# Expert weights loaded in 8 KB runs a partition, and a scatter that waits for the one before the last, in a hybrid retention / latent attention / mixture-of-experts kernel

## The chip, the cores and the metric

One core of one Trainium2 chip runs the whole program. The metric is the device time of one execution in microseconds (us). The engines are TensorE (PE, with PEld for its weight loads), VectorE (DVE), ScalarE (ACT), GpSimd (POOL) and SyncE (SP), which here only issues DMAs. Sixteen DMA engines move data between DRAM and SBUF, and serve all queues.

## The reference, cut to what matters

Two layers over 512 latent and 256 context tokens of 1024 features. Layer 0 mixes tokens by retention, layer 1 by latent attention; a mixture of experts follows each. The change lies in the mixture of experts and in the norm ahead of it:

```python
def moe_ffn(h, router_w, router_bias, w_gu, w_down, sh_gu, sh_down):
    s = sigmoid(h @ router_w)                 # 64 experts, 8 picked for each token
    ...
    gu = ragged_dot(h[tok], w_gu, sizes)      # w_gu: 64 x 1024 x 512, tokens sorted by expert
    g, u = split(gu, 2)
    y = ragged_dot(silu(g) * u, w_down, sizes)   # w_down: 64 x 256 x 1024
    routed = einsum('nkd,nk->nd', y, w)       # y put back in token order
    gs, us = split(h @ sh_gu, 2)
    return routed + (silu(gs) * us) @ sh_down
```

Here h is `modulate(rmsnorm(x), shift, scale)`. All is float32. Layer 0 routes 768 tokens (6144 picks), layer 1 only the 512 latent ones (4096 picks).

## The kernel before, in words

The program is a chain of stages, each a block with its own queues. The stages that the change touches are, once a layer:

- `norm_modulate(..., which=3)`: the norm. For each tile of 128 tokens DVE computes `h` in two instructions (lines 271 and 275), SP stores the tile in `h_dram` (line 227), PE transposes it in eight 128x128 pieces and ACT copies the result to `hT`. Layer 0 has six tiles, layer 1 four.
- `route`: router logits, the choice of experts, the shared expert, and a table that says for each block of 128 picks which rows of `h_dram` it takes and to which rows of `y_dram` it writes. Each expert has its own blocks; a block that isn't full has row numbers out of range, which are skipped.
- `experts`: a loop over the blocks (76 in layer 0, 68 in layer 1 with these inputs). For block b of expert e, SP loads three pieces of 1 MB (1,048,576 bytes): two halves of the gate/up weights (`raw_gu`, line 1120) and the down weights (`raw_down`, line 1126). POOL gathers 128 rows of h (`rows`, line 1153). ACT rounds each weight piece to the fast matmul type (`gu_hi` line 1257, `down_hi` line 1261), DVE makes the rest (`gu_lo` line 1315, `down_lo` line 1319), and PE multiplies in three passes, high by high, high by low, low by high. ACT copies the result out (`y`, line 1281), and POOL scatters it to `y_dram` (line 1165).
- `combine`: for each token the eight rows of `y_dram` are read back and summed (`picked`, line 1388), 16 KB in a row for each partition.

Weights are double buffered: `raw_gu[:, j, s]` for block parity j and half s, `raw_down[:, j]`. SP reloads a piece as soon as DVE has made the low part from it (`gu_ready`, `down_ready`). So the load for block b+2 starts when the split of block b has ended.

On PE one turn of the loop is: transposes of the gathered rows of block b+2 (line 1197), transposes of the product of block b (line 1214, which wait for DVE's `prod`, line 1327), 24 gate/up matmuls of block b+1, and 12 down matmuls of block b. On DVE and ACT the order is fixed by hand too: `prod` of block b+1 stands between the two gate/up splits of block b+2.

POOL works through pairs gather(b+4), scatter(b). A scatter first waits for `y_out`, then raises `y_left` (which lets ACT overwrite the buffer of `y`), then copies its row numbers (`to_row`, line 1161) and waits for `y_ready`:

```python
def scatter(i, j, first=False):
    b = 2 * i + j
    if not first:
        pool.wait_ge(y_out, 16 * b)
        pool.sem_inc(y_left, 1)
```

So scatter b starts only when scatter b-1 has landed.

How features lie on partitions: `"e (s k p) n -> e s p k n"` gives partition p the rows s*512 + k*128 + p, four rows of 512 floats (2 KB each) that stand 256 KB apart in DRAM; for the down weights two rows of 4 KB. The transposes of h and of the product cut them into pieces of 128 neighbouring columns, which fits this.

Of the kernel before, what the change touches and what calls it, by code (L numbers as in the profile page):

```python
# [180 lines left out]

def norm_modulate(k, ident, layer, which, norm_w, mod_dram, tiles, x_sb, hT, hT_lo=None, x_dram=None, h_dram=None, prefetch=()):

# [8 lines left out]
    with ExitStack() as ctx:  # L192
# [7 lines left out]
        rinv = k.sb(ctx, "rinv", [P, T])  # L200
        h = k.sb(ctx, "h", [P, 2, D])
        turned = k.ps(ctx, "turned", [P, 2, D])
        x_in, scale_in, shift_in = [k.sem("ctx_in"), k.sem("x_in")], k.sem("scale_in"), k.sem("shift_in")
# [44 lines left out]
        @block.vector  # L248
        def _(dve):
            def split(i):  # L250
                dve.wait_ge(hT_ready, i + 1)
                at = slice(i * P, (i + 1) * P)
                dve.tensor_tensor(hT_lo[:, :, at], turned[:, i % 2].rearrange("p (k m) -> p k m", k=KD), hT[:, :, at].bitcast(F32),
                                  ALU.subtract).then_inc(lo_ready, 1)

            dve.wait_ge(scale_in, 16 * (1 + len(streams)))
            for s in streams:
                dve.scalar_tensor_tensor(scale[:, s], scale[:, s], 1.0, gain[:], ALU.add, ALU.mult).then_inc(scale_ready, 1)
            dve.wait_ge(squares, n)
            dve.tensor_scalar(mse[:, t0:T], ms[:, t0:T], 1.0 / D, EPS, ALU.mult, ALU.add).then_inc(ms_ready, 1)  # L260
            dve.wait_ge(root_ready, 1)
            dve.reciprocal(rinv[:, t0:T], root[:, t0:T]).then_inc(rinv_ready, 1)
            dve.wait_ge(rinv_ready, 1)
            dve.wait_ge(scale_ready, len(streams))
            for i, t in enumerate(tiles):
                s = int(t >= TC)
                if i >= 2:
                    dve.wait_ge(h_turned, i - 1)
                    if h_dram is not None:
                        dve.wait_ge(h_out[i % 2], 16 * (i // 2))  # L270
                dve.scalar_tensor_tensor(h[:, i % 2], x_sb[:, t], rinv[:, t:t + 1], scale[:, s], ALU.mult, ALU.mult).then_inc(scaled, 1)
                dve.wait_ge(scaled, i + 1)
                if i == 0:
                    dve.wait_ge(shift_in, 16 * len(streams))
                dve.tensor_tensor(h[:, i % 2], h[:, i % 2], shift[:, s], ALU.add).then_inc(h_ready, 1)
                if hT_lo is not None and i:
                    split(i - 1)
            if hT_lo is not None:
                split(n - 1)
# [500 lines left out]
def route(k, ident, layer, hT, x_sb, tiles, book, mod_dram, rw, bias, lower):  # L780
# [18 lines left out]
    with ExitStack() as ctx:  # L799
# [57 lines left out]
        def _(sp):  # L857
            sp.dma_start(w_gu[:], a["sh_w_gu"][layer].rearrange("(k p) n -> p k n", p=P)).then_inc(gu_in, 16)
            sp.wait_ge(made, 1)
# [30 lines left out]
        def _(pe):  # L890
# [11 lines left out]

            pe.wait_ge(gu_in, 16)
            gate_up(0)
# [144 lines left out]
def experts(k, ident, layer, book, h_dram, y_dram):  # L1049
# [9 lines left out]
    with ExitStack() as ctx:  # L1059
# [32 lines left out]
        rows_in = [k.sem("rows_in0"), k.sem("rows_in1")]  # L1092
        y_out, y_left = k.sem("y_out"), k.sem("y_left")
        passed, cleared = k.sem("passed"), k.sem("cleared")
# [4 lines left out]
        block = ctx.enter_context(nc.Block())  # L1099
        gu_w = a["exp_w_gu"][layer].rearrange("e (s k p) n -> e s p k n", s=2, p=P)  # L1100
        down_w = a["exp_w_down"][layer].rearrange("e (k p) n -> e p k n", p=P)

# [39 lines left out]
        def _(pool):  # L1142
# [13 lines left out]
            def scatter(i, j, first=False):  # L1156
                b = 2 * i + j
                if not first:
                    pool.wait_ge(y_out, 16 * b)
                    pool.sem_inc(y_left, 1)  # L1160
# [4 lines left out]
                pool.indirect_dma_start(y_dram, bass.IndirectOffsetOnAxis(ap=to_row[:, j:j + 1], axis=0), y[:, j], None,  # L1165
                                        bounds_check=book.picks - 1, oob_is_err=False).then_inc(y_out, 16)

# [7 lines left out]
            for j in range(2):  # L1175
                gather(2, j)
                scatter(0, j, first=(j == 0))
            with pool.Fori(1, before_last) as i:
# [6 lines left out]
            pool.wait_ge(y_out, 16 * 2 * (last + 1))  # L1185
            pool.sem_inc(passed, 1)
# [121 lines left out]
        def _(dve):  # L1308
# [128 lines left out]
def expert_layer(k, ident, layer, x_sb, tiles, mod_dram, y_dram, out=None):  # L1437
    nc = k.nc
    n = len(tiles)
    with ExitStack() as ctx:  # L1440
        book = Book(k, ctx, str(layer), n)
        h_dram = nc.dram_tensor(f"h_{layer}", [n * P, D], F32).ap()
        with ExitStack() as normed:
# [3 lines left out]
            lower = k.sb(normed, "lower", [P, NG, NG])  # L1447
            loads = ((rw[:], k.a["router_w"][layer].rearrange("(k p) e -> p k e", p=P)),
                     (bias[:], k.a["router_bias"][layer].partition_broadcast(P)),
                     (lower[:], k.c["lower"].rearrange("p (g f) -> p g f", g=NG)))  # L1450
            norm_modulate(k, ident, layer, 3, k.a["norm_ffn"][layer], mod_dram, tiles, x_sb=x_sb, hT=hT, h_dram=h_dram, prefetch=loads)
            route(k, ident, layer, hT, x_sb, tiles, book, mod_dram, rw, bias, lower)
# [619 lines left out]
```

## Time and profile before

| | |
|---|---|
| median of 3 runs | 3632.31 us (3631.7 to 3634.09) |
| the profiled execution | 3631.86 us |
| its span (first to last instruction) | 3630.1 us |
| `experts`, first weight load to last scatter landed, layer 0 | 1326.7 to about 2141 us |
| the same, layer 1 | about 2841 to 3569 us |

The two `experts` stages are together some 1540 us, over 40% of the span. The profile lists, for each stretch of time, how busy each engine was, how busy the 16 DMA engines were on average (DMA share, 1.00 is all of the time) and what they moved. A DMA packet is one contiguous piece as an engine moves it.

### The profile page before, as it was taken

Reading aid. Unit: us, or ns where it says so; the run is one execution under the profiler, and the core shown is the slowest. Engines: PE = TensorE matmul, PEld = TensorE weight load, DVE = VectorE, ACT = ScalarE, POOL = GpSimd, SP = SyncE. Lnnn points to the kernel's source line nnn. Section 1 sums busy time; section 2 is a strip of 40 time slices with the busy share of each in tenths; the row PEclk is TensorE's granted clock in tenths of the full one; section 3 lists DMA queues with packets and bytes.
Section 4 is the critical chain, followed back from the end, with each engine's and each line's share of the span. In section 5 each row is a group of like instructions: output and inputs, shape, how many; then the busy total and the mean of one; then the engine's idle time right before and its main releaser. Section 6 shows DMA issues by size and latency. Waiting matters only on the chain. (4 is left out here: it accounts for less than half of the span.)

```text
span 3630.1 us, 43794 instructions
## 1 busy us (share of the span) xinstructions
PE 3020.1 (83%) x15207; PEld 2288.0 (63%) x15207; DVE 2062.6 (57%) x2149; ACT 1659.4 (46%) x1764; POOL 892.3 (25%) x754
## 2 busy tenths in 40 slices
PE   6869999999979759999999941878878599999992
PEld 2269696978858538777777731434445487777771
DVE  6641323232233448888888866242234588888886
ACT  5432222222220228777777731113321487777781
POOL 0000000000000154544555510022301344445550
PEclk9979999999989779999999975889987799999996
DMA  8732021111041339999999974100012699999995
GB/s 312 253 136 71 30 70 42 49 46 53 18 174 46 115 133 368 372 354 369 374 366 363 373 284 194 50 5 0 0 52 86 239 373 348 346 357 353 345 349 233
DMA packets 325066, 735.22 MB, mean 203 GB/s; under 512 B 37014, under 2 KB 74600, under 8 KB 321256
## 3 DMA queue, kind: packets, MB, share of 16 engines
q1 hardware_dynamic: 276764, 641.42, 49.5%
q0 software_dynamic: 44032, 84.06, 6.2%
q10 hardware_dynamic: 4176, 8.39, 0.6%
q8 instruction: 71, 1.16, 0.1%
q14 instruction: 23, 0.19, 0.0%
HBM read 711.32 MB, written 89.52 MB: 221 GB/s over the span
## 5 line engine op out<-in xcount | busy, mean ns | idle before, releaser
L1315 DVE TENSOR_TENSOR gu_lo<-raw_gu,gu_hi 128x2048 fp32r<-128x2048 f32 x288 | 659.9, 2292 | 197.6 <-ACT gu_hi L1257 195.4
L1257 ACT ACTIVATE gu_hi<-raw_gu 128x2048 fp32r<-128x2048 f32 x288 | 551.6, 1916 | 338.7 <-DMA raw_gu<-in_exp_w_gu 338.3
L80 PE MATMUL bank<-gu_hi,xT_hi 128*128 128x512 f32 x1152 | 473.4, 411 | 23.6 <-DVE gu_lo L1315 23.0
L82 PE MATMUL bank<-gu_hi,xT_lo 128*128 128x512 f32 x1152 | 456.5, 396 | 0.0
L81 PE MATMUL bank<-gu_lo,xT_hi 128*128 128x512 f32 x1152 | 455.6, 396 | 0.0
L80 PE MATMUL bank<-w_hi,hT_hi 128*128 128x256 f32 x1536 | 438.0, 285 | 16.6 <-issue 9.4
L82 PE MATMUL bank<-w_hi,hT_lo 128*128 128x256 f32 x1536 | 433.8, 282 | 0.0
L81 PE MATMUL bank<-w_lo,hT_hi 128*128 128x256 f32 x1536 | 430.8, 280 | 0.0
L1319 DVE TENSOR_TENSOR down_lo<-raw_down,down_hi 128x2048 fp32r<-128x2048 f32 x144 | 330.2, 2293 | 45.3 <-ACT down_hi L1261 36.2
L870 POOL MEMSET nowhere<- 128x224 uint32 (+1 forms) x2 | 0.5, 271 | 1345.9 <-POOLq L192 1345.9
L1153 POOL DMA_INDIRECT rows<-h,from_row x144 | 285.7, 1984 | 122.5 <-POOL from_row L1150 122.5
L80 PEld LDWEIGHTS bank<-w_hi,hT_hi 128*128 128x128 f32 x1536 | 292.3, 190 | 17.9 <-issue 10.3
L81 PEld LDWEIGHTS bank<-w_lo,hT_hi 128*128 128x128 f32 x1536 | 292.4, 190 | 0.0
L82 PEld LDWEIGHTS bank<-w_hi,hT_lo 128*128 128x128 f32 x1536 | 291.7, 190 | 0.0
L1261 ACT ACTIVATE down_hi<-raw_down 128x2048 fp32r<-128x2048 f32 x144 | 276.9, 1923 | 10.1 <-DMA raw_down<-in_exp_w_down 9.0
L80 PEld LDWEIGHTS bank<-gu_hi,xT_hi 128*128 128x128 f32 x1152 | 218.4, 190 | 87.5 <-DVE gu_lo L1315 45.0
L82 PEld LDWEIGHTS bank<-gu_hi,xT_lo 128*128 128x128 f32 x1152 | 218.0, 189 | 50.5
L81 PEld LDWEIGHTS bank<-gu_lo,xT_hi 128*128 128x128 f32 x1152 | 218.6, 190 | 42.3
L1165 POOL DMA_INDIRECT y<-y,to_row x144 | 177.8, 1235 | 235.3 <-ACT y L1281 135.9
L1161 POOL COPY to_row<-row_of 128x1 uint32 (+1 forms) x144 | 130.8, 909 | 412.9 <-DMA y<-y,to_row 412.8
L80 PE MATMUL bank<-down_hi,prodT_hi 128*128 128x512 f32 x576 | 226.4, 393 | 3.3 <-DVE prodT_lo L1331 3.3
L565 DVE TENSOR_TENSOR w_lo<-w,w_hi 128x2048 fp32r<-128x2048 f32 x28 | 64.1, 2293 | 288.6 <-ACT w_hi L483 288.6
(270 smaller groups left out, 5394.0 us busy)
## 6 DMA issues: line engine op xcount, KB each, us to landing
raw_gu<-in_exp_w_gu SPq DMA_DIRECT2D x288, 1024.0 KB, 15.9
raw_down<-in_exp_w_down SPq DMA_DIRECT2D x144, 1024.0 KB, 15.8
ring<-in_ada_w SPq DMA_DIRECT2D x24, 2048.0 KB, 10.5
picked<-y SPq DMA_DIRECT2D x20, 2048.0 KB, 15.2
w<-in_ret_w_in SPq DMA_DIRECT2D x32, 1024.0 KB, 5.8
raw_wo<-in_ret_w_o SPq DMA_DIRECT2D x8, 1024.0 KB, 5.4
raw_oT<-oT SPq DMA_DIRECT2D x4, 1536.0 KB, 8.0
h<-h SPq DMA_DIRECT2D x10, 512.0 KB, 2.6
```

What stands on the lines that cost most here:

```text
L80: pe.matmul(out, hi, w_hi, start=first, stop=False)
L81: pe.matmul(out, hi, w_lo, start=False, stop=False)
L82: return pe.matmul(out, lo, w_hi, start=False, stop=final)
L565: dve.tensor_tensor(w_lo[:, slot], raw[:, slot], w_hi[:, slot].bitcast(F32), ALU.subtract).then_inc(w_ready, 2)
L870: pool.memset(nowhere[:], NOWHERE).then_inc(made, 1)
L1153: pool.indirect_dma_start(rows[:, j], None, h_dram, bass.IndirectOffsetOnAxis(ap=from_row[:, j:j + 1], axis=0), bounds_check=h_dram.shape[ ...
L1161: pool.tensor_copy(to_row[:, j:j + 1], row_of[:, 1, bass.ds(b, 1)]).then_inc(to_ready, 1)
L1165: pool.indirect_dma_start(y_dram, bass.IndirectOffsetOnAxis(ap=to_row[:, j:j + 1], axis=0), y[:, j], None, bounds_check=book.picks - 1, oo ...
L1257: act.activation(gu_hi[:, j, s * HK:(s + 1) * HK], raw_gu[:, j, s], ACT.Copy).then_inc(gu_hi_ready[s], 1)
L1261: act.activation(down_hi[:, j], raw_down[:, j], ACT.Copy).then_inc(down_hi_ready, 1)
L1315: dve.tensor_tensor(gu_lo[:, j, at], raw_gu[:, j, s], gu_hi[:, j, at].bitcast(F32), ALU.subtract).then_inc(gu_ready[s], 1)
L1319: dve.tensor_tensor(down_lo[:, j], raw_down[:, j], down_hi[:, j].bitcast(F32), ALU.subtract).then_inc(down_ready, 1)
```

## The change

Partition p now takes neighbouring rows of each weight matrix: `(s p k)` in place of `(s k p)`, `(p k)` in place of `(k p)`. So the four 2 KB rows of a gate/up half, and the two 4 KB rows of the down weights, are one run of 8 KB. To match it, the columns of h and of the product are written in another order, so that the 128 columns that PE transposes in one piece belong to one k. The stored `h_dram` has the same order. The router's weights and the shared expert's gate/up weights are laid the same way, each in two DMAs. In the norm the first DVE instruction now writes a tile of its own (`scaled_x`), and DVE waits for the second to end before it goes on. Besides this the semaphore `y_out` is split by block parity, so that scatter b waits for scatter b-2 and not for b-1.

```diff
@@ norm_modulate
+                plain = scaled_x[:] if by_row else h[:, i % 2]
+                dve.scalar_tensor_tensor(plain, x_sb[:, t], rinv[:, t:t + 1], scale[:, s], ALU.mult, ALU.mult).then_inc(scaled, 1)
...
-                dve.tensor_tensor(h[:, i % 2], h[:, i % 2], shift[:, s], ALU.add).then_inc(h_ready, 1)
+                if by_row:
+                    dve.tensor_tensor(h[:, i % 2].rearrange("q (s k p) -> q s p k", s=2, p=P), plain.rearrange("q (s p k) -> q s p k", s=2, p=P),
+                                      shift[:, s].rearrange("q (s p k) -> q s p k", s=2, p=P), ALU.add).then_inc(h_ready, 1)
...
+                if by_row:
+                    dve.wait_ge(h_ready, i + 1)
@@ route
-            sp.dma_start(w_gu[:], a["sh_w_gu"][layer].rearrange("(k p) n -> p k n", p=P)).then_inc(gu_in, 16)
+            for s in range(2):
+                sp.dma_start(w_gu[:, s * KD // 2:(s + 1) * KD // 2], a["sh_w_gu"][layer].rearrange("(s p k) n -> s p k n", s=2, p=P)[s]).then_inc(gu_in, 16)
@@ experts
-        gu_w = a["exp_w_gu"][layer].rearrange("e (s k p) n -> e s p k n", s=2, p=P)
-        down_w = a["exp_w_down"][layer].rearrange("e (k p) n -> e p k n", p=P)
+        gu_w = a["exp_w_gu"][layer].rearrange("e (s p k) n -> e s p k n", s=2, p=P)
+        down_w = a["exp_w_down"][layer].rearrange("e (p k) n -> e p k n", p=P)
@@ experts, scatter
-                    pool.wait_ge(y_out, 16 * b)
+                    pool.wait_ge(y_out[j], 16 * i)
                     pool.sem_inc(y_left, 1)
...
-                                        bounds_check=book.picks - 1, oob_is_err=False).then_inc(y_out, 16)
+                                        bounds_check=book.picks - 1, oob_is_err=False).then_inc(y_out[j], 16)
...
-                scatter(0, j, first=(j == 0))
+                scatter(0, j, first=True)
@@ experts, multiply
-                dve.tensor_tensor(prod[:], act_g[:], gu_ps[j][:, FF:2 * FF], ALU.mult).then_inc(prod_ready, 1)
+                dve.tensor_tensor(prod[:].rearrange("q (k p) -> q p k", p=P), act_g[:].rearrange("q (p k) -> q p k", p=P),
+                                  gu_ps[j][:, FF:2 * FF].rearrange("q (p k) -> q p k", p=P), ALU.mult).then_inc(prod_ready, 1)
```

What this does to SP's queue in the loop of `experts` of layer 0 (ISA rows are register work, partly with the waits). First before:

```order
134 L1120 ISA [waits gu_ready0_255]
135 L1120 DMA raw_gu<-in_exp_w_gu 128x4x512
136 L1120 ISA [waits gu_ready1_256]
137 L1120 DMA raw_gu<-in_exp_w_gu 128x4x512
138 L1126 ISA [waits down_ready_258]
139 L1126 DMA raw_down<-in_exp_w_down 128x2x1024
```

And the same place in the changed kernel, whose lines stand nine further down:

```order
134 L1129 ISA [waits gu_ready0_256]
135 L1129 DMA raw_gu<-in_exp_w_gu 128x2048
136 L1129 ISA [waits gu_ready1_257]
137 L1129 DMA raw_gu<-in_exp_w_gu 128x2048
138 L1135 ISA [waits down_ready_259]
139 L1135 DMA raw_down<-in_exp_w_down 128x2048
```

Nothing moves in this queue; each load has become one run of 2048 floats for each partition.

POOL's queue at the step from the opening of `experts` into its loop (`to_row` and `from_row` are row numbers). First before:

```order
35 L1150 COPY from_row<-row_of 128x1 [waits turned_271]
36 L1153 DMA rows<-h,from_row 128x1024 [waits from_ready_263]
37 L1161 COPY to_row<-row_of 128x1 [waits y_out_267]
38 L1165 DMA y<-y,to_row 6144x1024 [waits to_ready_264,y_ready_281]
39 L1178 UNCONDITIONAL_BRANCH
40 L1178 ISA
41 L1150 ISA [waits turned_271]
42 L1150 COPY from_row<-row_of 128x1
43 L1151 REGISTER_ALU
44 L1153 DMA rows<-h,from_row 128x1024 [waits from_ready_263]
45 L1159 ISA
46 L1161 ISA [waits y_out_267]
```

And in the changed kernel:

```order
35 L1159 COPY from_row<-row_of 128x1 [waits turned_273]
36 L1162 DMA rows<-h,from_row 128x1024 [waits from_ready_264]
37 L1170 COPY to_row<-row_of 128x1
38 L1174 DMA y<-y,to_row 6144x1024 [waits to_ready_265,y_ready_283]
39 L1187 UNCONDITIONAL_BRANCH
40 L1187 ISA
41 L1159 ISA [waits turned_273]
42 L1159 COPY from_row<-row_of 128x1
43 L1160 REGISTER_ALU
44 L1162 DMA rows<-h,from_row 128x1024 [waits from_ready_264]
45 L1168 REGISTER_ALU
46 L1170 ISA [waits y_out0_268]
```

The order of the queue is the same. Scatter 1 has lost its wait, and each later one waits for the semaphore of its own parity.

## Rows read from the trace of the kernel before

**Rows 1.** The page's first line.

```profile
span 3630.1 us, 43794 instructions
```

**Rows 2.** Windows: each engine's busy us (x instructions), TensorE clock, DMA share, GB/s.

```profile
1365.21:1421.25 56.04, 56.04 (x278) 46.83 (x277) 51.56 (x37) 48.17 (x42) 26.36 (x23) 1.00 1.02 369
1421.25:2110.75 689.50, 638.28 (x3043) 511.88 (x3042) 571.77 (x396) 530.74 (x462) 357.81 (x262) 1.00 1.01 367
2880.73:2966.22 85.49, 85.49 (x416) 70.34 (x415) 78.02 (x55) 72.48 (x63) 38.26 (x35) 1.00 1.00 360
2966.22:3530.23 564.01, 526.06 (x2486) 419.31 (x2485) 467.60 (x325) 434.36 (x379) 276.28 (x215) 1.00 0.99 351
```

**Rows 3.** Windows, tile y alone: ACT's copies, then POOL's scatters (x count).

```profile
1421.25:2110.75 689.50, 0.00 (x0) 0.00 (x0) 0.00 (x0) 66.58 (x66) 77.25 (x66) 1.00 1.01 367
2966.22:3530.23 564.01, 0.00 (x0) 0.00 (x0) 0.00 (x0) 54.41 (x55) 74.20 (x54) 1.00 0.99 351
```

**Rows 4.** Waits, 1421.25 to 2110.75: us in total, times, longest us.

```profile
POOL to_row L1161 <- DMA y<-y,to_row: 178.8, 65, 4.7
ACT gu_hi L1257 <- DMA raw_gu<-in_exp_w_gu: 153.9, 131, 2.9
DVE gu_lo L1315 <- ACT gu_hi L1257: 99.4, 112, 2.4
...
PE bank L1214 <- DVE prod L1327: 41.7, 52, 1.7
```

**Rows 5.** DMA, 1421.25 to 2110.75: packets, MB, share; and landing.

```profile
q1 hardware_dynamic: 87830, 207.92, 83.5%
q0 software_dynamic: 18989, 45.30, 17.1%
...
raw_gu<-in_exp_w_gu SPq DMA_DIRECT2D x131, 1024.0 KB, 16.1
```

**Rows 6.** DMA, 2966.22 to 3530.23: packets, MB, share of 16 engines.

```profile
q1 hardware_dynamic: 72067, 170.73, 85.9%
q0 software_dynamic: 15337, 26.97, 12.8%
```

**Rows 7.** DMA, 13.5 to 20 us, conditioning weights in 2 KB pieces.

```profile
q1 hardware_dynamic: 1261, 2.55, 105.0%
```

**Rows 8.** DMA, 182 to 189 us, x and constants, mostly 4 KB pieces.

```profile
q1 hardware_dynamic: 758, 2.91, 102.2%
```

**Rows 9.** DMA, 2336 to 2341 us, attention weights, mostly 8 KB pieces.

```profile
DMA packets 289, 2.15 MB, mean 431 GB/s; under 512 B 16, under 2 KB 16, under 8 KB 57
...
q1 hardware_dynamic: 289, 2.15, 102.2%
```

**Rows 10.** DMA, 2170 to 2200 us, `picked` in combine, 16 KB pieces.

```profile
q1 hardware_dynamic: 879, 12.81, 100.5%
```

**Rows 11.** Lines 1327, 1334 and 275: ns min/median/max, first and last start.

```profile
L1327 DVE TENSOR_TENSOR prod<-act_g,bank x144: 407/414/422, 1350.9 to 3555.5; 128x256 f32<-128x256 f32 x144
L1334 DVE CAST y<-y x2: 402/432/462, 1327.3 to 2841.4; 112x256 f32<-112x256 uint32 x1, 96x256 f32<-96x256 uint32 x1
L275 DVE TENSOR_TENSOR h<-h,shift x22: 1224/1224/1226, 196.4 to 2753.8; 128x1024 f32<-128x1024 f32 x22
```

**Rows 12.** Timeline, 1607 to 1622 us: start, us, instruction, idle before and releaser.

```profile
1607.96 1.03 PE L1197 MATMUL bank<-ident,rows 128*128 128x128 f32 x8
...
1609.84 0.18 POOL L1161 COPY to_row<-row_of 128x1 uint32 x1 [4.55 <-DMA y<-y,to_row]
...
1612.46 1.43 POOL L1165 DMA_INDIRECT y<-y,to_row  x1 [2.44 <-ACT y L1281]
...
1614.94 3.06 POOL L1153 DMA_INDIRECT rows<-h,from_row  x1 [0.85 <-POOL from_row L1150]
```

**Rows 13.** Line 1153, the gathers: from issue to landing.

```profile
DMA to landing us min/median/max: 4.8/8.1/10.8
```

**Rows 14.** Line 1165, the scatters: from issue to landing.

```profile
DMA to landing us min/median/max: 2.1/7.8/9.5
```

More of the change, by code:

```diff
@@ L178, in _, with norm_modulate @@
                 add_bias(last, j)
-def norm_modulate(k, ident, layer, which, norm_w, mod_dram, tiles, x_sb, hT, hT_lo=None, x_dram=None, h_dram=None, prefetch=()):
+def norm_modulate(k, ident, layer, which, norm_w, mod_dram, tiles, x_sb, hT, hT_lo=None, x_dram=None, h_dram=None, prefetch=(), by_row=False):
     nc = k.nc
@@ L201, in norm_modulate @@
         h = k.sb(ctx, "h", [P, 2, D])
+        scaled_x = k.sb(ctx, "scaled_x", [P, D]) if by_row else None
         turned = k.ps(ctx, "turned", [P, 2, D])
@@ L270, in _ @@
                         dve.wait_ge(h_out[i % 2], 16 * (i // 2))
-                dve.scalar_tensor_tensor(h[:, i % 2], x_sb[:, t], rinv[:, t:t + 1], scale[:, s], ALU.mult, ALU.mult).then_inc(scaled, 1)
+                plain = scaled_x[:] if by_row else h[:, i % 2]
+                dve.scalar_tensor_tensor(plain, x_sb[:, t], rinv[:, t:t + 1], scale[:, s], ALU.mult, ALU.mult).then_inc(scaled, 1)
                 dve.wait_ge(scaled, i + 1)
@@ L274, in _ @@
                     dve.wait_ge(shift_in, 16 * len(streams))
-                dve.tensor_tensor(h[:, i % 2], h[:, i % 2], shift[:, s], ALU.add).then_inc(h_ready, 1)
+                if by_row:
+                    dve.tensor_tensor(h[:, i % 2].rearrange("q (s k p) -> q s p k", s=2, p=P), plain.rearrange("q (s p k) -> q s p k", s=2, p=P),
+                                      shift[:, s].rearrange("q (s p k) -> q s p k", s=2, p=P), ALU.add).then_inc(h_ready, 1)
+                else:
+                    dve.tensor_tensor(plain, plain, shift[:, s], ALU.add).then_inc(h_ready, 1)
+                if by_row:
+                    dve.wait_ge(h_ready, i + 1)
                 if hT_lo is not None and i:
@@ L901, in gate_up @@
                 mm.then_inc(gu_done, 1)
-            pe.wait_ge(gu_in, 16)
+            pe.wait_ge(gu_in, 32)
             gate_up(0)
@@ L1092, in experts @@
         rows_in = [k.sem("rows_in0"), k.sem("rows_in1")]
-        y_out, y_left = k.sem("y_out"), k.sem("y_left")
+        y_out, y_left = [k.sem("y_out0"), k.sem("y_out1")], k.sem("y_left")
         passed, cleared = k.sem("passed"), k.sem("cleared")
@@ L1184, in _ @@
                     scatter(i, j)
-            pool.wait_ge(y_out, 16 * 2 * (last + 1))
+            for j in range(2):
+                pool.wait_ge(y_out[j], 16 * (last + 1))
             pool.sem_inc(passed, 1)
@@ L1447, in expert_layer @@
             lower = k.sb(normed, "lower", [P, NG, NG])
-            loads = ((rw[:], k.a["router_w"][layer].rearrange("(k p) e -> p k e", p=P)),
+            loads = ((rw[:, 0:KD // 2], k.a["router_w"][layer].rearrange("(s p k) e -> s p k e", s=2, p=P)[0]),
+                     (rw[:, KD // 2:KD], k.a["router_w"][layer].rearrange("(s p k) e -> s p k e", s=2, p=P)[1]),
                      (bias[:], k.a["router_bias"][layer].partition_broadcast(P)),
                      (lower[:], k.c["lower"].rearrange("p (g f) -> p g f", g=NG)))
-            norm_modulate(k, ident, layer, 3, k.a["norm_ffn"][layer], mod_dram, tiles, x_sb=x_sb, hT=hT, h_dram=h_dram, prefetch=loads)
+            norm_modulate(k, ident, layer, 3, k.a["norm_ffn"][layer], mod_dram, tiles, x_sb=x_sb, hT=hT, h_dram=h_dram, prefetch=loads, by_row=True)
             route(k, ident, layer, hT, x_sb, tiles, book, mod_dram, rw, bias, lower)
```

## The prediction

> **What bounds the kernel now.** I read the page first, for the span [rows 1], then the stretches of the two `experts` stages [rows 2], the waits inside them [rows 4], and last what the DMA engines spend on each queue [rows 5, 6]. Only the stages that the change touches matter, and of these the loop of `experts` is by far the longest.
>
> Each stage has two regimes. In the first six turns of layer 0 and the first nine of layer 1, PE is busy all of the time: 56.04 us for 6 turns is 9.34 us a turn, 85.49 us for 9 turns is 9.50 us [rows 2]. After that PE has gaps: layer 0 needs 689.50 us for 66 turns, 10.45 us each, and layer 1 564.01 us for 54 turns, 10.44 us each [rows 2, 3] (the 55th copy of y starts at the window's end). What is late there shows in the waits: ACT waits 153.9 us for `raw_gu` to land, DVE 99.4 us for ACT, PE 41.7 us for DVE's `prod`, which stands behind a late split in DVE's queue [rows 4]. The chain starts at the weight loads. They are late because the DMA engines are full: their share is 1.01 and 0.99 in the slow regime, and 1.02 and 1.00 already in the fast one [rows 2], in which the two blocks loaded ahead are used up. A load of 1 MB takes 16.1 us to land [rows 5]; with the splits on ACT and DVE and short waits behind it that fills the two turns (20.9 us) for which a buffer is held. So the loop is bound by DMA-engine time, and the next bound is PE at 9.34 and 9.50 us a turn.
>
> **DMA time of a turn.** Layer 0: the weights' queue takes 0.835 x 689.5 / 66 = 8.72 us, gathers and scatters 0.171 x 689.5 / 66 = 1.79 us [rows 5]. Layer 1: 0.859 x 564.0 / 54 = 8.97 us and 0.128 x 564.0 / 54 = 1.34 us [rows 6]. A turn loads 3.146 MB of weights.
>
> **What 8 KB runs are worth.** Engine time per MB depends on the piece, as four stretches show in which one kind dominates: 2 KB pieces 1.05 x 6.5 / 2.55 = 2.68 us per MB [rows 7], mostly 4 KB pieces 1.022 x 7 / 2.91 = 2.46 [rows 8], mostly 8 KB pieces 1.022 x 5 / 2.15 = 2.38 [rows 9], 16 KB pieces 1.005 x 30 / 12.81 = 2.35 [rows 10]. Rows 9 also show that an SP load of rows of 8 KB goes out as pieces that long (of 289 packets only 57 are under 8 KB), and rows 10 that neighbouring rows are joined into one piece. So I take the new loads as 8 KB pieces.
>
> By these prices the weights of a turn cost 3.146 x (2/3 x 2.68 + 1/3 x 2.46) = 8.2 us now and 3.146 x 2.38 = 7.48 us after. The stages themselves show 8.72 and 8.97 us, 6.5% and 9.5% more than 8.2. No row tells whether that surplus is a price for each piece, which mostly goes with the pieces, or for each byte, which stays. The bounds are therefore 7.48 us, and 7.48 x 1.065 = 7.97 us in layer 0, 7.48 x 1.095 = 8.19 us in layer 1. With gathers and scatters unchanged the DMA time of a turn is 9.27 to 9.76 us in layer 0 and 8.82 to 9.53 us in layer 1.
>
> Layer 1 is then bound by PE: 9.50 us, and I take 9.55, since the two bounds lie close and each load that comes late costs a little. Layer 0 stays just above PE's 9.34: the middle is 9.52, and for the same reason I take 9.60. That saves 66 x (10.45 - 9.60) = 56.1 us and 54 x (10.44 - 9.55) = 48.1 us, together 104 us.
>
> The DMA page of the Trainium skill ("DMA: Bandwidth & Descriptors", section "Where 436 GB/s comes from") speaks against all of this: it has transfers from HBM to SBUF bound at about 358 GB/s a core on the HBM side. The stages move 367 and 351 GB/s, which looks like that cap; but 431 GB/s was read from DRAM on the same queue [rows 9]. By the page's rule the sum would be 0 us, by the rows it is 104 us. By that rule the rival "bytes" below would hold, and the trace disagrees.
>
> **The strided writes.** `prod` and the ten tiles of h are read in order and written with a step of 128 floats. The nearest row is the cast of the table, 256 elements a partition written with a step of 128 floats: 402 ns for the first of the two, against 414 ns for the plain `prod` of 256 elements [rows 11]. So I cost them at nothing. If a strided write took twice as long, `prod` would be hidden (DVE is busy 51.56 of 56.04 us even in the PE-bound turns [rows 2], 0.75 us a turn free), and the norms would pay 10 x 1.22 = 12.2 us [rows 11], since PE and ACT there wait for h. The added wait behind each tile costs at most the overlap of two DVE instructions, estimated at 0.2 us for ten tiles each, 2 us at most; I take 1. The Trainium skill's page "SBUF — State Buffer" (section "Door 1: The DMA port swizzle") has 16-byte lines, and a penalty for each access that goes to a new one, which every strided float here does. The cast does not show it.
>
> **The scatters.** POOL's 178.8 us of waits for the landing of the scatter before [rows 4] go. That alone gains next to nothing: scatter b-1 issues at 1612.46 because it waited for ACT's y, not for the landing at 1609.84 [rows 12], and no other engine is shown waiting for POOL. At each stage's end the last scatter's row numbers can be copied earlier; I take 1 us for both stages, which cancels the norm's 1 us. Worth more is what the old wait would do with slower scatters: it caps the turn at landing plus some 3 us, and that cover is now gone as a risk.
>
> The other edits (router weights, shared gate/up weights in two DMAs) are loads that land under the norm or under the routing, cost nothing, and gain at most 1 us.
>
> **The sum.** 3631.9 us for the profiled execution (0.4 us under the median of the runs) - 104 = about 3528 us.
>
> **The rivals.**
> - *PE at once.* If the surplus goes with the pieces, both layers run at PE's pace: 66 x 1.11 = 73 us and 54 x 0.94 = 51 us, in all 124, and the time is 3508 us. For it: the lower bounds, 9.27 and 8.82 us, are under PE's 9.34 and 9.50. Against it: there is then no spare DMA time in layer 0 to make up for an uneven moment.
> - *Stutter.* DMA time comes out at the upper bounds, and with nothing to spare some turns wait 0.2 us more: 9.96 and 9.70 us a turn, savings 32 and 40 us, 3560 us.
> - *Late gathers, slower than before.* The indirect transfers share the engines with the weights. A scatter that is alone lands in 2.1 us, one in the stream in 7.8 us [rows 14]; gathers take 4.8 to 10.8, median 8.1 us [rows 13]. So each spends 3.3 to 5.7 us behind weight pieces. If it waits behind a number of pieces, not of bytes, that grows with the piece: from 207.92 MB / 87830 = 2.4 KB [rows 5] to 8 KB, 3.3 times, and a gather lands after 4.8 + 3.3 x 3.3 = 16 us or more. The gather issues 7.0 us after the transposes that free its buffer (1607.96 to 1614.94 [rows 12]) and must land two turns after them. It decides from 7.0 + landing = 2 x 10.45, a landing of 13.9 us. At 17 us a turn is 12.0 us: 120 x 1.55 = 186 us slower, 3818 us. For it: the landings under load. Against it: a whole load is only 64 KB for each engine either way, about 2.4 us of work, which limits how long one turn of service can be.
> - *Bytes, no change.* The stage is at a limit for bytes, which the pieces don't move: 3632 us. Against it: rows 9 and 10 on the same queue.
> - *Strided writes cost double.* The norms add 12 us: 3540 us.
>
> **How the numbers follow.** Forecast (3518 to 3545 us) 0.56; PE at once 0.20; stutter 0.10; strided writes at double 0.04; late gathers 0.06, of which 0.05 end slower than before; bytes 0.04. The range runs from 3506, just past the PE bound, to 3572, which takes in the upper bounds of both layers, a stutter beyond the 3560 worked out, and leaves the late gathers, the cap and the thinnest ends out. A measurement of this kernel can tell about 0.2%, 7 us, from no change: faster 0.91, within it 0.04, slower 0.05.
>
> **What would show it.** Packets of the weights' queue in these stages near 8 KB, some 430 a turn with the small ones where there are 1330. Weights at 7.5 to 8.2 us of DMA time a turn. The time between copies of y at 9.5 to 9.6 us, PE busy over 97% of the stage. ACT's wait for `raw_gu` well under a third of 153.9 us, and landings under 14 us. `prod` still at 0.41 us and the tiles of h at 1.22 us. Gathers and scatters that still land in 8 to 11 us. I am wrong if the packets stay at 2 and 4 KB, if the rate in the stage stays at 367 GB/s with 8 KB packets, or if PE comes to wait for `rows`.

## The result, and the profile after

| | before | after |
|---|---|---|
| median of 4 runs | 3632.01 us (3629.47 to 3634.09) | 3573.51 us (3568.84 to 3583.97) |
| ratio, with its 95% interval | | 0.9846 [0.983, 0.9862] |
| the profiled execution, and its span | 3631.86, 3630.1 us | 3583.97, 3582.0 us |

The kernel is faster by 58 us, where 104 were forecast. The time lies just outside the range (3506 to 3572). The profiled execution of after is the longest of its four, 10 us over the median; what follows compares it with that of before, 47.9 us apart.

The windows of the two `experts` stages are cut as in [rows 2]: where PE has no gaps, and the rest. The columns are the window and its length, the busy us (and instructions) of PE, PEld, DVE, ACT and POOL, the granted clock, the DMA share and GB/s.

```profile
1371.35:1502.11 130.76, 130.76 (x646) 109.27 (x645) 121.74 (x85) 112.64 (x98) 51.00 (x56) 1.00 0.98 386
1502.11:2082.48 580.37, 553.31 (x2670) 451.40 (x2669) 511.91 (x347) 464.84 (x407) 352.10 (x230) 1.00 0.99 383
2855.99:2979.48 123.49, 123.49 (x600) 101.60 (x599) 113.23 (x79) 104.49 (x91) 47.31 (x52) 1.00 0.97 377
2979.48:3501.27 521.79, 503.27 (x2395) 406.32 (x2393) 459.44 (x313) 417.57 (x365) 293.32 (x204) 1.00 0.96 357
```

The two long windows with `y` alone (the fourth number is ACT's copies, the fifth POOL's scatters):

```profile
1502.11:2082.48 580.37, 0.00 (x0) 0.00 (x0) 0.00 (x0) 58.55 (x59) 82.72 (x58) 1.00 0.99 383
2979.48:3501.27 521.79, 0.00 (x0) 0.00 (x0) 0.00 (x0) 52.60 (x53) 72.18 (x52) 1.00 0.96 357
```

PE's own pace now lasts 14 turns in layer 0 (130.76 / 14 = 9.34 us) and 13 in layer 1 (9.50 us), where it lasted 6 and 9. After that a turn takes 580.37 / 58 = 10.01 us and 521.79 / 52 = 10.03 us, where it took 10.45 and 10.44 and where I had forecast 9.60 and 9.55. PE still has gaps in both layers.

From the first to the last copy of y, layer 0 takes 734.5 us where it took 768.4 (forecast 712.3), layer 1 658.8 where it took 682.1 (forecast 634.0). All the rest is 9 us longer: 4.1 us in the norm of layer 0 (18.7 to 22.8 us from its first h to the end of its last copy to `hT`); 3.2 us in the opening of `experts` behind it (38.6 to 41.8 us from the first weight load to the first copy of y), of which 1.2 us are made up ahead of the norm; and 3.0 us between the two stages, 2.9 of them in the norm of layer 1. So 57.2 us are gained in the loops, 47 less than forecast, and 9 lost outside them.

The DMA part of layer 0's long window: packets, size and rate; then the queues with packets, MB and share of the 16 engines; then the issues, with the median from issue to landing.

```profile
DMA packets 41687, 222.50 MB, mean 383 GB/s; under 512 B 9682, under 2 KB 9682, under 8 KB 19381
...
q1 hardware_dynamic: 25092, 182.74, 81.9%
q0 software_dynamic: 16595, 39.75, 17.4%
...
raw_gu<-in_exp_w_gu SPq DMA_DIRECT2D x115, 1024.0 KB, 15.6
raw_down<-in_exp_w_down SPq DMA_DIRECT2D x58, 1024.0 KB, 15.3
y<-y,to_row POOLq DMA_INDIRECT x58, 9.1
rows<-h,from_row POOLq DMA_INDIRECT x57, 10.4
```

The pieces are what was forecast: 25092 / 58 = 433 packets a turn on the weights' queue, against some 1330 [rows 5]. The loads land almost as late as before, though (15.6 us, where it was 16.1), and the DMA share is still 0.99. The DMA time of the weights by that share is 0.819 x 580.37 / 58 = 8.20 us a turn, above the forecast's upper bound of 7.97.

The waits of the same window (total us, times, longest us):

```profile
POOL y L1174 <- ACT y L1291: 168.3, 55, 5.7
ACT gu_hi L1267 <- DMA raw_gu<-in_exp_w_gu: 110.3, 111, 2.1
DVE gu_lo L1325 <- ACT gu_hi L1267: 55.3, 89, 1.7
...
PE bank L1224 <- DVE prod L1337: 25.3, 44, 1.2
```

It is the picture of [rows 4] made smaller: the weights are late, ACT waits for them (110.3 us in 58 turns where it was 153.9 in 66), and DVE and PE behind it. The scatter's wait for a landing has gone; POOL waits for ACT's y in its place.

The two DVE instructions that now write with a step (ns min/median/max, against 407/414/422 and 1224/1224/1226 [rows 11]):

```profile
L1337 DVE TENSOR_TENSOR prod<-act_g,bank x144: 592/605/634, 1356.0 to 3507.5; 128x256 f32<-128x256 f32 x144
L278 DVE TENSOR_TENSOR h<-scaled_x,shift x10: 1918/1940/1947, 1194.9 to 2727.6; 128x1024 f32<-128x1024 f32 x10
```

Both are longer, by 0.19 and 0.72 us.

### The profile page after: what moved, and what is told of

Its sections match the earlier page's. It is cut to its first block and busy times, and to the rows that moved or that the text cites. A ratio compares the mean times of both kernels' runs of the same rounds, so it can differ in the third digit from the quotient of the medians.

```text
span 3582.0 us, 43728 instructions
## 1 busy us (share of the span) xinstructions
PE 3009.7 (84%) x15207; PEld 2295.4 (64%) x15207; DVE 2092.8 (58%) x2149; ACT 1657.4 (46%) x1764; POOL 928.3 (26%) x754
## 5 line engine op out<-in xcount | busy, mean ns | idle before, releaser
L1162 POOL DMA_INDIRECT rows<-h,from_row x144 | 327.7, 2276 | 122.5 <-POOL from_row L1159 120.8
L1174 POOL DMA_INDIRECT y<-y,to_row x144 | 190.6, 1323 | 553.9 <-ACT y L1291 518.6
L82 PE MATMUL bank<-down_hi,prodT_lo 128*128 128x512 f32 x576 | 227.4, 395 | 0.0
```

The costliest lines, as they stand in the source:

```text
L82: return pe.matmul(out, lo, w_hi, start=False, stop=final)
L1162: pool.indirect_dma_start(rows[:, j], None, h_dram, bass.IndirectOffsetOnAxis(ap=from_row[:, j:j + 1], axis=0), bounds_check=h_dram.shape[ ...
```

## The cause: the fullest of the 16 DMA engines

I had taken the DMA time of a turn from the mean share of the 16 engines. A load is complete only when the last engine is, and the mean doesn't show whether they end together. The trace has the 16 times at which the engines report their parts of a transfer, though not which engine reported when. Worked out from it, the mean over four or five loads of one buffer, layer 0 in 1700 to 1800 us and layer 1 in 3200 to 3300 us (the range is over the six buffers):

| kernel, layer | first to last engine | the rest behind which engines |
|---|---|---|
| before, layer 0 | 9.1 to 9.7 us | 12 engines within 2.5 us, four later ones spread over the last 5 to 6 us |
| before, layer 1 | 9.0 to 10.6 us | one engine 5.4 to 7.1 us behind all others |
| after, layer 0 | 9.0 to 9.7 us | 12 engines in the first 2 us, one between, three in the last 1.1 us |
| after, layer 1 | 9.5 to 10.7 us | one engine 6.8 to 8.1 us behind all others |
| before and after, `picked` loads of `combine`, with no gathers beside them | 0.2 to 1.3 us, single loads | none |

My account is that the gathers and scatters make some engines late. A block has 128 slots, and only its first slots hold rows of 4 KB; a skipped slot is a 4-byte packet. Counted from the routing, the blocks hold 81.9 rows in layer 0 and 61.1 in layer 1 on average (one padding block each is left out). The full slots are always the low ones, so the engines that serve the low partitions move more, in every block that isn't full.

Which engine serves which partition matters here. The DMA page of the Trainium skill ("DMA: Bandwidth & Descriptors", section "The descriptor swizzle") gives one engine four neighbouring partitions and the four that lie 32 above them, within one half of 64, for a plain transfer to 128 partitions. By that map the fullest engine has 7.65 of its 8 rows in layer 0 and 7.13 in layer 1. The next ones have 7.57, 7.47 and 7.25 in layer 0, close behind it, and 6.73 in layer 1, which fits three or four late engines there and one here. No single row of the trace shows the map; the experiments with the layout of slots below decide between it and "eight neighbours each", and agree with the Trainium skill.

The price of one packet, the median over all packets of a size, also worked out from the trace: 84 ns for 2 KB, 159 for 4 KB, 309 for 8 KB, 611 for 16 KB. (In layer 0's long window the mean of the 8 KB packets is 340 ns beside the median of 309: 95% of the surplus lies in the 7% of them that take over 400 ns.) The fullest engine's time in a turn is then the weights, 64 x 0.084 + 16 x 0.159 = 7.92 us before and 24 x 0.309 = 7.42 us after, then 0.07 us of small packets, and two transfers of rows, 2 x 7.65 x 0.159 = 2.43 us in layer 0 and 2 x 7.13 x 0.159 = 2.27 us in layer 1:

| turn, us | layer 0 worked out | measured | layer 1 worked out | measured |
|---|---|---|---|---|
| before | 10.42 | 10.45 | 10.26 | 10.44 |
| after | 9.92 | 10.01 | 9.75 | 10.03 |

This also answers most of a question that I had not asked: why both layers of before ran at the same 10.45 us, although layer 1 moves fewer rows. The rows of layer 1 cost 0.45 us less on the average engine (1.34 against 1.79 us), but only 0.16 us less on the fullest one. The measured turns of layer 1 are 0.18 and 0.28 us above the sums, and no run tells why. The sums also rest on the medians. At the means of the packets the fullest engine of after would need 24 x 0.340 + 0.07 + 2.45 = 10.68 us, more than the measured turn of 10.01, so the long packets would have to fall mostly on other engines, which the trace can't show. I formed this account after the result; the experiments below test it.

## The experiments

In each of these the interval is the 95% one of the ratio to the kernel before on the same chip.

### Each half of the change alone

`runs_only` has the 8 KB runs and everything else of the change, with the old wait:

```diff
-                    pool.wait_ge(y_out[j], 16 * i)
+                    pool.wait_ge(y_out, 16 * b)
...
```

> The changed kernel (3573.5 us, turns of 10.01 and 10.03 us) with the old wait on scatters: one semaphore, scatter b waits for scatter b-1. Theory 'fullest engine': a turn lasts as long as the DMA engine that serves partitions whose rows are always real, 24 pieces of 8 KB at 309 ns and 16 rows of 4 KB at 159 ns = 9.96 us; the scatter's wait is not in it, so 3573 us within 8. Rival 'POOL cycle': POOL's turn is then the scatter's landing, measured at 9.1 us in the changed kernel, plus 0.2 us copy and 0.96 us to its use = 10.3 us, above 10.0, so 110 turns longer by 0.3 us: about 3606 us.

Measured 3716.61 us, 1.0239 [1.021, 1.0267]: slower than before by 87 us, and 143 us slower than the whole change. The window of layer 0's steady turns (65 turns, 11.10 us each):

```profile
1426.00:2147.46 721.46, 639.23 (x2990) 522.20 (x2990) 568.23 (x391) 526.39 (x456) 301.09 (x260) 0.96 0.92 346
```

The waits of `runs_only`, 1500 to 2100 us:

```profile
POOL to_row L1170 <- DMA y<-y,to_row: 247.7, 53, 6.7
...
PE bank L1206 <- DMA rows<-h,from_row: 69.1, 38, 6.4
```

Its DMA issues in the same window (median us to landing at the end of each row):

```profile
raw_gu<-in_exp_w_gu SPq DMA_DIRECT2D x108, 1024.0 KB, 7.5
...
y<-y,to_row POOLq DMA_INDIRECT x54, 8.3
```

And POOL's timeline (start, us, instruction, idle before it and what ended it):

```profile
1799.44 0.79 POOL L1170 COPY to_row<-row_of 128x1 uint32 x1 [4.14 <-DMA y<-y,to_row]
1801.19 2.55 POOL L1174 DMA_INDIRECT y<-y,to_row  x1 [0.96 <-POOL to_row L1170]
1803.73 0.21 POOL L1159 COPY from_row<-row_of 128x1 uint32 x1
1804.79 1.05 POOL L1162 DMA_INDIRECT rows<-h,from_row  x1 [0.85 <-POOL from_row L1159]
1810.55 0.18 POOL L1170 COPY to_row<-row_of 128x1 uint32 x1 [4.72 <-DMA y<-y,to_row]
1811.69 2.40 POOL L1174 DMA_INDIRECT y<-y,to_row  x1 [0.96 <-POOL to_row L1170]
```

Here DMA isn't the bound: the share is 0.92 and weights land in 7.5 us. The bound is a cycle on POOL: scatter, landing, copy of the row numbers, next scatter. Over 54 turns of this window a scatter starts 8.92 us before the next copy, and the copy starts 2.20 us before the next scatter, together 11.12 us, the measured turn. The two parts add up to the turn in every kernel with one scatter a turn; what makes them the bound is that neither has slack. The copy follows the landing in nearly all turns (53 waits), and the scatter follows the end of the copy by 1.01 us, where 0.96 is the least. In the kernel before the same two parts are 8.01 and 2.48 us, and some 0.5 us of the second is still a wait for ACT's y (the copy takes 1.02 us and what follows it 0.96): the cycle stood just under the DMA-bound turn. With 8 KB pieces the first part takes 0.9 us more and the cycle is on top. The late POOL also issues gathers late, PE waits for `rows`, and its granted clock comes to 0.96, so that part of the stretch ran at 1.2 in place of 2.4 GHz. I had this cycle as a theory before the run, and priced it at a quarter of what it costs (33 of 143 us).

`wait_only` is the kernel before with the new wait alone:

```diff
-                    pool.wait_ge(y_out, 16 * b)
+                    pool.wait_ge(y_out[j], 16 * i)
...
```

> The kernel before with the scatter's wait alone changed (scatter b waits for scatter b-2), weights as before. Both theories: POOL's turn before is 7.8 + 1.2 = 9.0 us, under the 10.45 us of the loop, so 3632 us within 5. If the wait alone brought part of the 58 us gained, it would be under 3620 us.

Measured 3627.19 us, 0.9991 [0.9978, 1.0003]: no measurable difference, turns of 10.44 and 10.36 us. So the new wait is worth nothing alone and 143 us beside the 8 KB runs. Neither half gives the gain: before 3632, wait alone 3627, runs alone 3717, both 3574.

### Slots laid out over the engines

If the fullest engine is the bound, then the same rows put in other slots must make the turn shorter, with no byte or packet changed. Only the cast that writes the table of row numbers changes, on DVE and once a layer (in the second layout it is four casts). The first pair spreads the full slots as they should lie if an engine serves eight neighbouring partitions:

```diff
-dve.tensor_copy(table_f.rearrange("b o p -> b p o"), table)
+dve.tensor_copy(table_f.rearrange("b o (g c) -> b c g o", g=16), table.rearrange("b (c g) o -> b c g o", g=16))
...
```

`after_spread` is the changed kernel with it:

> The changed kernel with the slots of a block laid on other partitions: slot c*16+g stands on partition g*8+c, so a block that isn't full has its real rows on all groups of eight partitions and not only on the first ones. Same bytes, same packets. Theory 'fullest engine' with one DMA engine for each eight neighbouring partitions: the fullest engine then takes about 5.6 rows for each gather or scatter in layer 0 and 4.2 in layer 1 in place of 8, 7.47 + 2 x 5.6 x 0.159 = 9.25 us and 8.8 us, so PE's pace of 9.34 and 9.50 us holds in all turns: 3573 - 39 - 28 = about 3507 us. Theory 'mean share' (all engines full, as I predicted): no change, 3573 us. If the engines serve other groups of partitions than neighbouring eights, also no gain.

`before_spread` is the kernel before with it:

> The kernel before (3632 us) with the same new layout of the slots, weights in 2 and 4 KB pieces. Theory 'fullest engine': 64 x 0.084 + 16 x 0.159 = 7.92 us of weights plus 1.78 us of rows in layer 0 (9.7 us a turn), 1.35 us in layer 1 (9.3, so PE's 9.50): 66 x 0.72 + 54 x 0.94 = 98 us saved, 3534 us, which is less than the changed kernel takes. Theory 'mean share': 3632 us.

Measured 3549.8 us, 0.9766 [0.9744, 0.9787], and 3601.19 us, 0.9911 [0.9889, 0.9933]. Both are faster than without it, by 24 and 29 us, but by far less than expected. By the map above this layout leaves 7.33 and 6.45 rows on the fullest engine. For `after_spread` that gives 9.82 and 9.54 us a turn, and 9.88 and 9.65 were measured; for `before_spread` it gives 10.32 and 10.04, and 10.36 and 10.06 were measured. So the account stood, and the map of eight neighbours was wrong. These four agreements came after the fact, since the map was taken up to fit them. The next layout is made for the other map, with its times put down beforehand:

```diff
-dve.tensor_copy(table_f.rearrange("b o p -> b p o"), table)
+for o in range(2):
+    for hi in range(2):
+        dve.tensor_copy(table_f[:, o, 64 * hi:64 * (hi + 1)].rearrange("b (x e y) -> b x y e", x=2, y=4),
+                        table[:, :, o].rearrange("b (x y h e) -> b x y h e", x=2, y=4, h=2)[:, :, :, hi])
...
```

It leaves 5.56 rows on the fullest engine in layer 0 and 4.24 in layer 1. `spread_other` is the changed kernel with it:

> The changed kernel with the slots spread in a third layout. The second layout gave turns of 9.88 us in layer 0 and 9.65 us in layer 1 (changed kernel) and 10.36 and 10.06 us (kernel before). Counting the real rows of each block from the routing, these four numbers fit a fullest engine if an engine serves the partitions 4m to 4m+3 and 4m+32 to 4m+35 of one half (counted: 9.82, 9.54, 10.32, 10.04 us), and not if it serves eight neighbours. Sixteen slots in a row are therefore laid on the sixteen groups of that kind. Theory 'fullest engine': 5.6 rows at most in layer 0 and 4.2 in layer 1, 9.3 and 8.9 us of DMA work, so PE's 9.34 and 9.50 us in nearly all turns: 3550 - 30 - 4 = about 3516 us. Rival, that some other unevenness holds it: the turns stay at 9.6 us or more and the time over 3535 us.

Measured 3514.45 us, 0.9679 [0.965, 0.9708], 2 us from the expectation, and the lowest median of all. Its windows (56 turns each) and its DMA queues and issues, 1600 to 2050 us:

```profile
1370.10:1893.14 523.04, 523.00 (x2576) 436.77 (x2574) 487.43 (x337) 450.01 (x392) 207.96 (x223) 1.00 1.01 405
2813.56:3345.54 531.98, 531.95 (x2576) 437.34 (x2574) 487.91 (x337) 449.94 (x392) 208.34 (x223) 1.00 0.99 383
```

```profile
q1 hardware_dynamic: 20566, 149.73, 81.4%
q0 software_dynamic: 13824, 33.39, 18.8%
...
raw_gu<-in_exp_w_gu SPq DMA_DIRECT2D x94, 1024.0 KB, 7.8
```

523.04 / 56 = 9.34 us and 531.98 / 56 = 9.50 us: both layers run at PE's pace, and the weights land in 7.8 us where it was 15.6. From the first to the last engine a load now takes 1.7 to 2.3 us, where it took 9.0 to 10.7. The rival of the expectation, another unevenness, did not show. The DMA share has not moved (0.99 to 1.01). This row and that of after look alike in that column, and only one of the two kernels is bound by DMA.

`before_spread_other` has this layout and nothing of the change:

> The kernel before with the same third layout, weights in 2 and 4 KB pieces: 64 x 0.084 + 16 x 0.159 + 5.56 x 2 x 0.159 = 9.8 us a turn in layer 0, 9.4 us in layer 1, so PE's 9.50: 3630 - 66 x 0.66 - 54 x 0.94 = about 3536 us, with nothing of the change under test in it. Rival: over 3560 us.

Measured 3535.81 us, 0.9722 [0.969, 0.9755], 0.2 us from the expectation. So close a hit is luck, as its four runs span 23 us and the turns of layer 0 are 0.14 us over the sum. The last part of its layer 0 (48 turns, 9.90 us each; 9.76 worked out) and most of layer 1 (61 turns, 9.50 us each):

```profile
1581.84:2057.15 475.31, 458.21 (x2208) 373.81 (x2206) 415.46 (x289) 386.21 (x337) 267.31 (x190) 1.00 1.03 392
2845.10:3424.59 579.49, 579.45 (x2806) 476.41 (x2804) 529.30 (x367) 490.00 (x428) 306.55 (x240) 1.00 1.03 382
```

The layout of the slots alone is worth 97 us on the kernel before, more than the whole change (58). The change still adds 21 us on top of it (no run of the one is as slow as any of the other), most of them in layer 0, where 2 and 4 KB pieces keep the fullest engine above 9.34 us. In that layer a load still takes 8.0 to 8.3 us from the first to the last engine, although the rows are now nearly even (4.71 to 5.56 for each engine); in layer 1, at PE's pace, it takes 2.6 to 3.2 us. And in `runs_only`, with the slots as uneven as in after, it takes only 1.3 to 2.5 us. So a wide spread tells that the fullest engine sets the turn, and not how uneven the work is.

### The old wait with DMA time to spare

`spread_old_wait` is `spread_other` with `pool.wait_ge(y_out, 16 * b)`, as in `runs_only`. It asks whether the new wait matters only while the engines are overfull:

> The changed kernel with the third layout of the slots and with the old wait on scatters (scatter b waits for scatter b-1). With plain slots the old wait cost 143 us beside the 8 KB runs. POOL's turn is the scatter's landing plus 1.2 us; with the slots spread the landing is 8.0 us, so 9.2 us, under PE's pace: about 3520 to 3530 us if that sum is the whole of it. Rival, that the old wait also makes the two indirect transfers queue one behind the other: turns of 10 us and more, over 3570 us.

Measured 3639.07 us (median of 10, 3594.22 to 3668.89), 0.9985 [0.9955, 1.0015]: the old wait takes back all that the change and the layout gain together, and 125 us lie between this kernel and `spread_other`. The rival of the expectation held; the sum that gave 3520 to 3530 us failed in the landing, which it took at 8.0 us. Waits, 1500 to 2000 us:

```profile
POOL to_row L1170 <- DMA y<-y,to_row: 203.8, 46, 6.6
...
PE bank L1206 <- DMA rows<-h,from_row: 53.4, 23, 5.5
```

The same POOL cycle closes again: 8.85 + 2.17 = 11.02 us over 54 turns of layer 0. In layer 1 the first 40 turns hold PE's 9.5 us, with 8.08 us to the landing and 1.54 us after it, and the later ones take 10.3. So with 8 KB pieces a landing of some 9 us can stay even where the engines have time to spare, as in layer 0, and need not, as in the first 40 turns of layer 1; the wait has to go with this layout too.

### The length of the pieces

`pieces_4k` is the changed kernel with each weight load issued as two DMAs that bring 4 KB a partition (the semaphores' targets are doubled to match):

```diff
-sp.dma_start(raw_gu[:, j, s], gu_w[...])
+for c in range(2):
+    sp.dma_start(raw_gu[:, j, s, 2 * c:2 * c + 2], gu_w[...][:, 2 * c:2 * c + 2])
...
```

> The changed kernel (3573.5 us) with each weight load cut into two DMAs of 4 KB for each partition: same bytes, same layout, 48 pieces a turn on each engine in place of 24. Theory 'fullest engine' at the floor prices of the trace (8 KB 309 ns, 4 KB 159 ns, so 9 ns for each piece beside 36.6 ns a KB): 48 x 0.159 - 24 x 0.309 = 0.22 us a turn more in the 107 turns that DMA holds, about 3597 us, and more turns of that kind. Rival, that the gain came from something else than the pieces' length (order in DRAM): 3574 us.

Measured 3611.15 us, 0.9949 [0.9934, 0.9965]. The turns are 10.21 and 10.27 us, 0.20 and 0.24 above those of after; the packets' prices say 48 x 0.159 - 24 x 0.309 = 0.22. Only 5 and 7 turns at the start are at PE's pace instead of 14 and 13, which is most of why the total is 14 us above the expectation. The rival, 3574 us, did not come. So the length of the pieces counts, at 0.2 us a turn from 4 to 8 KB; the step from 2 to 4 KB was not run by itself.

### The steps on DVE

`read_step` is the changed kernel with DVE reading its operands with a step and writing in order:

```diff
-dve.tensor_tensor(prod[:].rearrange("q (k p) -> q p k", p=P), act_g[:].rearrange("q (p k) -> q p k", p=P), ...)
+dve.tensor_tensor(prod[:].rearrange("q (k p) -> q k p", p=P), act_g[:].rearrange("q (p k) -> q k p", p=P), ...)
```

> The changed kernel with the permutation turned round in DVE's two instructions: written in order, read with a step of 4 floats (h) or 2 floats (prod), in place of read in order and written with a step of 128 floats. Same values at the same places. Theory 'a strided write is what costs': h back from 1.94 to 1.22 us and prod from 0.605 to 0.41 us; norms 10 x 0.72 = 7 us shorter, the loop unchanged since DMA holds it: about 3566 us. Rival 'any stride costs': 1.94 and 0.605 us stay, 3573 us.

Measured 3578.26 us, 0.9857 [0.9827, 0.9886], the same as after: the 7 us expected did not come. Its two lines:

```profile
L1337 DVE TENSOR_TENSOR prod<-act_g,bank x144: 405/414/429, 1357.1 to 3497.4; 128x256 f32<-128x256 f32 x144
L278 DVE TENSOR_TENSOR h<-scaled_x,shift x10: 1965/2000/2008, 1195.1 to 2725.1; 128x1024 f32<-128x1024 f32 x10
```

`prod` reads with a step of 2 floats and is back at 0.414 us; h reads with a step of 4 and costs as much as with the written step of 128. And `prod`'s 0.19 us are hidden, as forecast: the loops take 732.9 and 653.1 us, where after took 734.5 and 658.8. `spread_read` puts the same edit on `spread_other`:

> Both together: the third layout of the slots and the strided reads. If both hold, about 3509 us (the 3516 us expected of the layout less 7).

Measured 3515.11 us, 0.9685 [0.9654, 0.9717]: no difference from `spread_other` either.

`pe_step` is `spread_other` with no reordering on DVE; PE's transposes read columns with a step instead:

```diff
-mm = pe.transpose(turn_ps[:, kk * P:(kk + 1) * P], rows[:, j, kk * P:(kk + 1) * P], ident[:])
+piece = rows[:, j].rearrange("q (s p k) -> q s p k", s=2, p=P)[:, kk // 4, kk % 4]
+mm = pe.transpose(turn_ps[:, kk * P:(kk + 1) * P], piece, ident[:])
```

> The changed kernel with the third layout of the slots, and with no permutation on DVE at all: h and prod are written in order as in the kernel before (no extra tile, no extra wait), and PE's transposes read their 128 columns with a step of 4 floats (h and the gathered rows) or 2 floats (prod). If PE reads strided columns at its plain price: norms 7 us shorter than in the spread kernel's 3514.5 us, so about 3507 us. Rival, that a stride costs PE as well: turns longer than 9.34 and 9.50 us, since ten transposes stand in each turn on the engine that is then the bound; at double price for them 1.1 us a turn, over 3600 us.

Measured 3527.14 us, 0.9708 [0.9692, 0.9724], 13 us behind `spread_other`. One group of eight transposes in each timeline, first `spread_other`, then `pe_step`:

```profile
1706.14 1.03 PE L1207 MATMUL bank<-ident,rows 128*128 128x128 f32 x8
```

```profile
1700.36 1.11 PE L1202 MATMUL bank<-ident,rows 128*128 128x128 f32 x8
```

The turns become 9.45 and 9.60 us: 0.1 us on the engine that is the bound makes the loops 12 us longer, which outweighs the 7 us that the norms get back. Most of the 0.1 is in these transposes. The other 7 us between the two profiled executions lie in stages that the edit does not touch, such as the 5 us between the loop of layer 0 and the norm of layer 1.

## Why the prediction was right in direction and wrong in size

**What bounds the kernel now: right as to DMA, incomplete as to which.** DMA set the turn and PE was the next bound, at 9.34 and 9.50 us, as `spread_other` shows by running at just these.

**"DMA time of a turn": the step that failed.** It took the weights' and the rows' time from the mean over 16 engines, 1.79 and 1.34 us for the rows. The rows that count are those of the fullest engine, 2.43 and 2.27 us. With the forecast's own lower bound for the weights (7.48 us) this gives 9.91 and 9.75 us a turn, not 9.27 and 8.82, and neither layer reaches PE's pace. Measured were 10.01 and 10.03. Of the 56 us between the forecast and the profiled execution, the loops are 22 (layer 0) and 25 (layer 1); against the median of the runs the miss is 46 us. What the mean hid stood in the same trace: 9 to 10 us between the first and the last engine of a load, against at most 1.3 us where no gathers run.

**"What 8 KB runs are worth": the mechanism right, the size 0.2 us off.** By the packets' medians the weights go from 7.92 to 7.42 us, 0.50 a turn, where the stretches of [rows 7 to 9] gave 0.72. Over 120 turns that is 60 us, and the loops gained 57; that these two agree is partly luck, as both layers also gained turns at PE's pace. The surplus of 6.5 and 9.5% above 8.2 us, which I had left open between pieces and bytes, did not go: by the mean share the weights still took 8.20 us a turn in layer 0 of after. It is no price of bytes either, as `spread_other` moves the same bytes in the same packets at 0.827 x 523.04 / 56 = 7.72 us. It lies in the few long packets, and what these wait for no run tells.

**The signs.** The packets came (433 a turn), and the scatters and gathers landed in 9.1 and 10.4 us. The others did not: turns of 10.0 us and not 9.5 to 9.6, 8.20 and 8.36 us of DMA time for the weights by the mean share and not 7.5 to 8.2, PE busy 95% and 96% of the long windows and not over 97%, landings of 15.6 us and not under 14, ACT's wait at 110.3 us and not under a third of 153.9.

**The strided writes: wrong.** They cost 0.19 us on `prod`, which is hidden as I had said it would be, and 0.72 us on each tile of h, which is not: the two norms are 4.1 and 2.9 us longer, 7 us together where I took 1 us. I forecast 12.2 us only for a doubling, and gave it 0.04. The cast in [rows 11] was a bad witness: no row shows what it costs without a step, so it could not show that the step was free. The Trainium skill's rule ("SBUF — State Buffer", section "Door 1: The DMA port swizzle"), that an access which goes to another 16-byte line pays a penalty, agrees with the measured 1.94 against 1.22 us.

**The scatters: right alone, wrong beside the runs.** "That alone gains next to nothing" is what `wait_only` shows. I also named its cap, landing plus 3 us, but called it cover against slower scatters and put no number on it. With the landing of 7.8 us [rows 14] that is 10.8 us, more than the turn of before, so the 3 us were too many; 2.0 are measured. The cap is worth 143 us of the result. The cap could have been read ahead: 8.0 us to the landing, 1.0 for the copy and 1.0 behind it in the kernel before are 10.0 us, above the forecast turn of 9.6 even if no landing got longer.

**The rivals.** Late gathers did not come: in layer 0's long window they land at a median of 10.4 us (8.1 over the whole kernel before [rows 13]), under the 13.9 from which it decides. The bytes rival, 3632 us, fell with the result, and with 405 GB/s in `spread_other`. So did the rule of the Trainium skill ("DMA: Bandwidth & Descriptors", section "Where 436 GB/s comes from") that caps a core near 358 GB/s: this case's windows pass it. PE at once was wrong for this change. Its time of 3508 us is reached within 7 us by the slot layout, which I did not think of. Stutter, at 3560 us, came nearest, but for another reason than that DMA time has nothing to spare.

**The range.** Its upper end took the bounds of the mean prices plus a stutter. The fullest engine was in neither.

## What to carry to other kernels

A mean share of the DMA engines near 1.0 doesn't tell how much the engines have to do; look at the spread of the 16 completions of one load. Where it is wide, the fullest engine sets the pace. Count then which transfers are uneven over the partitions (gathers with skipped slots are), and even them out before you lengthen the packets. And when an edit is costed at nothing because another limit hides it, write down that limit's turn beside the forecast turn: a serial chain of 10.0 us is cover at 10.45 and a bound at 9.6.

## What the runs showed of the hardware

- A DMA engine's packet costs about 9 ns and 37.5 ns a KB (1024 bytes): 84, 159, 309 and 611 ns for 2, 4, 8 and 16 KB, by the medians.
- One core drew 405 GB/s through a loop of loads, gathers and scatters in `spread_other`, with the same packets that gave 383 in after. Only the division of the rows over the engines differs. The layouts can't tell an engine from the group of partitions that it serves.
- Float32 `TENSOR_TENSOR` on DVE: a read step of 2 floats is free (0.414 us for 256 elements), one of 4 floats costs as much as a written one of 128 (2.00 and 1.94 us for 1024 elements, 1.22 in order). A read step of 4 floats in PE's transposes costs 0.08 us on eight (1.11 against 1.03 us).
- With 8 KB packets beside them, scatters in the serial chain take 0.9 us longer from their start to the next copy (8.9 against 8.0 us). Why 8.9 us stay in layer 0 of `spread_old_wait`, where weights land in 7.5 us, no run tells; whether it is the serial chain itself or the order in which an engine takes its queues was not tried.
